# A two-layer hybrid decoder trunk on eight cores: attention's product as its own VectorE step, and attention tiles redistributed between two projections

### What does this kernel compute?

```python
SEQ, D_MODEL, D_FF, CONV_K, Q_BLOCK = 2048, 1024, 2816, 31, 128

def stick_breaking_attention(q, k, v):          # 8 heads of 64
    for i in range(s // Q_BLOCK):
        z = jnp.einsum("bhqd,bhkd->bhqk", qb, kb).astype(jnp.float32) * scale
        mask = s_pos < t_pos
        log_1m_beta = jnp.where(mask, -jax.nn.softplus(z), 0.0)
        log_beta = -jax.nn.softplus(-z)
        log_a = log_beta + lax.cumsum(log_1m_beta, axis=3, reverse=True) - log_1m_beta
        a = jnp.where(mask, jnp.exp(log_a), 0.0)
        outs.append(jnp.einsum("bhqk,bhkd->bhqd", a.astype(vb.dtype), vb))
...
        h = rmsnorm(x, g_ffn[l])
        up = causal_dwconv(h @ w_up[l], ffn_conv_w[l], ffn_conv_b[l])
        gate, val = jnp.split(up, 2, axis=-1)
        x = x + (jax.nn.silu(gate) * val) @ w_down[l]
```

### What does the change do?

Three things change in the order of the steps. The product `e * f` leaves the step `sa` and becomes a step `mu` of its own, which comes after the clamp and after at most one filler operation. A filler is half of a convolution tap, or, in the down projection, one of the 8 scalings `n1s` of the next panel's norm. The taps and scalings that follow a tile's step are gathered ahead of it in `todo`, and the first of them is used as filler. The tiles placed in the down projection go from 28 to 18 for the panels with 32 tiles (`i + 1` = 1 and 5), so that the up projection gets 14 in place of 4; the other panels keep 16, 28 and 28.

```diff
-    def slot_steps(i, n):
+    def slot_steps(i, n, fill=()):
         add("sa", i, n)
+        for f in fill:
+            add(*f)
+        add("mu", i, n)
         if n >= 2 and slot(i, n - 2)[4]:
             add("ao", i, slot(i, n - 2)[0])
...
-        n_dn = min(ns, 28)
+        n_dn = (16, 18, 28, 28)[ns // 16 - 1] if ns else 0
         n_up = ns - n_dn
...
         for u in range(44):
             add("up", i, u)
+            todo = []
+            while a is not None and done_k < 31 and 12 + (k_up - 12) * (u + 1) // (37 if early else 44) > done_k:
+                todo += [("cv", a, done_k, 0), ("cv", a, done_k, 1)]
+                done_k += 1
             if n_up * (u + 1) // 44 > done_s:
-                slot_steps(a, done_s)
+                slot_steps(a, done_s, todo[:1])
+                todo = todo[1:]
                 add("ue", i, u)
                 add("sb", a, done_s)
                 done_s += 1
             else:
                 add("ue", i, u)
-            while a is not None and done_k < 31 and 12 + (k_up - 12) * (u + 1) // (37 if early else 44) > done_k:
-                add("cv", a, done_k)
-                done_k += 1
+            for f in todo:
+                add(*f)
...
+            todo = []
+            while a is not None and done_k < 31 and k_up + (31 - k_up) * (n + 1) // 13 > done_k:
+                todo += [("cv", a, done_k, 0), ("cv", a, done_k, 1)]
+                done_k += 1
+            if x is not None and 4 <= n < 12:
+                todo.append(("n1s", x, n - 4))
             if n < 28 and a is not None and n_dn * (n + 1) // 28 > done_s - n_up:
-                slot_steps(a, done_s)
+                slot_steps(a, done_s, todo[:1])
+                todo = todo[1:]
                 add("sb", a, done_s)
                 done_s += 1
             if a is not None and n in (28, 29):
                 slot_steps(a, ns + n - 28)
-            while a is not None and done_k < 31 and k_up + (31 - k_up) * (n + 1) // 13 > done_k:
-                add("cv", a, done_k)
-                done_k += 1
+            for f in todo:
+                add(*f)
...
-                elif 4 <= n < 12:
-                    add("n1s", x, n - 4)
...
                         e.tensor_scalar_min(out=ee[g % 3][:, :, c0:512], in0=ee[g % 3][:, :, c0:512],
                                             scalar1=CLAMP).then_inc(sm["cp"], 1)
+                elif k == "mu":
+                    n = s[2]
                     if 1 <= n <= NSLOT[i]:
...
                 elif k == "cv":
                     t = s[2]
-                    for c in range(2):
+                    for c in range(2) if len(s) == 3 else s[3:]:
```

### Where does the old version spend its time?

How to read it: one execution, slowest core, us unless ns; L and a number is a source line. 1 busy time by engine, 2 the same in 40 slices (tenths; PEclk the granted TensorE clock), 3 DMA queues, 4 the chain that set the end, 5 groups by cost and what they waited for, 6 DMA issues and landing times.

```text
span 2384.0 us, 37691 instructions; the slowest of 8 cores (2365.4 to 2384.0 us)
## 1 busy us (share of the span) xinstructions
PE 2013.9 (84%) x9560; PEld 811.7 (34%) x9560; DVE 1568.5 (66%) x2422; ACT 1527.9 (64%) x2185; POOL 477.1 (20%) x497
## 2 busy tenths in 40 slices
PE   2769878988689988799888988899878998879898
PEld 1325322443224422234433533234222342223343
DVE  1757775588644878555886676658875487754583
ACT  1554667567776688894455466755768758879351
POOL 0010441013300033300241023111332102221032
PEclk9769999999889988899999999999999999889899
DMA  8628996645367444376686532235222351112443
GB/s 201 154 50 190 213 217 150 187 124 132 86 131 176 150 103 108 78 174 188 158 162 169 184 131 89 93 122 170 89 71 86 109 185 63 58 37 67 141 141 116
DMA packets 107051, 313.23 MB, mean 131 GB/s; under 512 B 12320, under 2 KB 13344, under 8 KB 106272
## 3 DMA queue, kind: packets, MB, share of 16 engines
q1 hardware_dynamic: 95904, 261.54, 33.8%
q0 software_dynamic: 10944, 49.29, 14.9%
HBM read 318.64 MB, written 66.06 MB: 161 GB/s over the span
## 4 chain that ended last, share of the span: by engine, by line
PE 50%; ACT 18%; DVE 14%; issue 13%; DMA 2%; POOL 1%; ACTq 1%; DVEq 0%; SPq 0%; POOLq 0%
PE ps L859 13%; PE ps L872 9%; PE ps L730 4%; ACT e L990 4%; PE ps L840 4%; PE ps L788 4%; ACT sp L1005 4%; PE ps L719 4%; DVE acc L1221 3%; ACT L889 3%; DVE e L1191 3%; ACT f L996 2%; PE ps L798 2%; PE ps L779 2%; PE ps L767 2%
## 5 line engine op out<-in xcount | busy, mean ns | idle before, releaser
L859 PE MATMUL ps<-hT,W 128*128 128x512 bf16 x2816 | 668.3, 392 | 92.7 <-DVE G L1266 61.5
L859 PEld LDWEIGHTS ps<-hT,W 128*128 128x128 bf16 x2816 | 270.2, 100 | 457.0 <-issue 181.5
L1005 ACT ACTIVATE sp<-e 128x1024 f16<-128x1024 bf16 (+2 forms) x320 | 296.8, 927 | 142.4 <-DVE e L1191 140.1
L1191 DVE TENSOR_SCALAR e<-e 128x1024 bf16<-128x1024 bf16 (+2 forms) x320 | 168.7, 527 | 284.0 <-ACT e L990 283.3
L872 PE MATMUL ps<-actb,W 128*128 128x512 bf16 x1408 | 354.3, 392 | 0.9 <-POOL actb L635 0.9
L990 ACT ACTIVATE e<-ps 128x1024 bf16<-128x1024 f32 (+2 forms) x320 | 285.1, 891 | 104.6 <-PE ps L772 56.6
L1221 DVE SCALAR_TENSOR_TENSOR acc<-hc,pv,acc 128x512 f32<-128x512 f32 x480 | 351.6, 785 | 0.0
L1198 DVE TENSOR_TENSOR f<-e,f 128x1024 bf16<-128x1024 bf16 (+2 forms) x320 | 221.5, 692 | 133.6 <-ACT f L996 130.5
L996 ACT ACTIVATE f<-ps 128x1024 bf16<-128x1024 f32 (+2 forms) x320 | 286.2, 894 | 29.7 <-PE ps L788 27.1
L635 POOL TENSOR_TENSOR actb<-G,V 128x1024 bf16<-128x1024 f32 x88 | 207.6, 2377 | 305.4 <-ACT G L1091 305.3
L788 PE MATMUL ps<-sp,chs 128*128 128x512 f16 (+3 forms) x640 | 183.4, 370 | 98.5 <-ACT sp L1005 96.3
(11 more groups left out here) (108 smaller groups left out, 2085.6 us busy)
## 6 DMA issues: line engine op xcount, KB each, us to landing
W<-wb SPq DMA_DIRECT2D x252, 512.0 KB, 3.5
W<-wb SPq DMA_DIRECT2D x112, 352.0 KB, 3.0
xr<-xs SPq DMA_DIRECT2D x96, 256.0 KB, 4.2
W<-w POOLq DMA_DIRECT2D x36, 512.0 KB, 12.3
xr<-x SPq DMA_DIRECT2D x72, 256.0 KB, 4.8
wb<-W SPq DMA_DIRECT2D x36, 512.0 KB, 10.6
wb<-w POOLq DMA_DIRECT2D x36, 512.0 KB, 8.3
xs<-X SPq DMA_DIRECT2D x32, 256.0 KB, 4.8
```

Source lines behind the costliest of these rows:

```text
L859: ins = e.matmul(ps[:, b, :], lhsT=wt[:, 256 * kk + c:256 * kk + c + 128], rhs=hT2[:, kk, :], start=kk == 0, stop=kk == 7)
L1005: e.activation(out=sp[g % 2][:, :, c0:512], in_=ee[g % 3][:, :, c0:512], func=AF.Ln, bias=1.0).then_inc(sm["ln"], 1)
L1191: e.tensor_scalar_min(out=ee[g % 3][:, :, c0:512], in0=ee[g % 3][:, :, c0:512], scalar1=CLAMP).then_inc(sm["cp"], 1)
```

### What were the times without the change?

| | us |
|---|---|
| time, median of 3 runs | 2390.44 (2387.67 to 2518.95) |
| profiled execution, its own time | 2385.54 |
| its span on the slowest core | 2384.0 (cores: 2365.4 to 2384.0) |
| TensorE busy | 2013.9 (84%) |
| VectorE busy | 1568.5 (66%) |
| ScalarE busy | 1527.9 (64%) |
| GpSimd busy | 477.1 (20%) |
| half of a convolution tap on VectorE (480 operations) | 351.6 in all, 785 ns each |
| TensorE's and ScalarE's waits for the product `e * f` | 10.0 and 4.8 in all |
| chain that ended last: TensorE, ScalarE, VectorE, issue | 50%, 18%, 14%, 13% |

### Faster or slower?

New time over old: 0.9949, so faster.

The kernel after takes 2377.67 us (median of 6 runs, 2376.25 to 2381.17) against 2390.45 us before. The ratio is 0.9949, 95% interval 0.9935 to 0.9962: 0.5% faster, within the 2% band. The die median went from 2378.8 us (before, in the runs of the first four experiments) to 2368.4 us; each is good to about 1 us. Busy times hardly moved.

The account below looks back on a forecast made before the run. The prediction took TensorE to bound the kernel over each panel's two projections, never alone, with ScalarE and VectorE as near rivals. It summed 2390 - 12 (tile move) - 6 (filler) to about 2372 us, range 2350 to 2393.

Parts of the forecast that it names:

- the larger term: 32-tile panels: 10 tiles each move from down to up projection, removing no work but using idle time better, -12 us.
- the idle of the down projection to fall by about 6 us in each panel, that of the up projection to stay: TensorE's idle in the 32-tile panels: about 6 us less per down projection, unchanged in the up projection, -12 us.
- the 25 us that 10 tiles cost ScalarE: 32-tile panels: 25 us of ScalarE work leaves the down projection, giving 86 us in the up projection, 60 in the down.
- The filler's term: Up projections with 20 and 36 tiles: 10 us of VectorE's second-exponential wait filled in each, under a sixth recovered, -6 us.
- where VectorE is busy under 60% of the time: Down projections: two of three waits for the second exponential have no filler or lie here, so they don't count.
- The late product: Behind the filler: the product comes some tenths of a us later; its readers waited only 10.0 and 4.8 us.
- The feared crowding: Strongest way to slower: 14 up-projection tiles crowd like 20 elsewhere, 10 us more idle per panel against 6 gained, 2397 us.

Follow-up runs that it names:

- the first four experiments: Kernel before with only the tile move, 1.0009; kernel after with the old split, 0.9967; with filler in up projections only, 1.0006; with 10 down-projection tiles, 0.9856.

### Why was the prediction right, and where its steps failed?

The prediction was 2372 us, 2350 to 2393, as the sum of two terms: 12 us from moving 10 attention tiles of each 32-tile panel out of the down projection, and 6 us from the filler, half a convolution tap or a scaling that VectorE does ahead of the product. The kernel took 2377.67 us, 0.51% or 12.8 us less than before, where 18 were forecast. The range held, but it held the time before as well; the larger term did not come, and the smaller one came out larger than forecast, so that the total is in part luck.

**Main cause of the outcome.** The filler is what made the kernel faster. With the product as a step of its own behind a filler and the old split of tiles, the ratio to the kernel before was 0.9967 (0.9949 to 0.9985); with the tiles moved and nothing else, it was 1.0009 (0.9992 to 1.0025). The same by the mean span of a die's four cores, as the median over the executions with a mean granted clock of 0.927 or more: 2378.8 us before, 2366.6 with the filler alone, 2374.3 with the move alone, 2368.4 with both. The filler alone reaches what both reach. The move is worth 0 to 5 us by itself and nothing on top of the filler.

**The failed step: "the idle of the down projection to fall by about 6 us in each panel, that of the up projection to stay".** The first half was nearly right: with the move alone TensorE's idle in the down projections fell by 4.6 and 3.8 us. The second half was wrong: it rose by 3.9 and 5.5 us in the up projections. The reasoning put the 25 us that 10 tiles cost ScalarE into a stretch with room for it and did not ask behind what each tile would queue. Two of the 14 tiles land right behind a pair of SiLUs, where one of the four had stood before. There ScalarE runs two SiLUs (2.01 us), a table load (1.28 us) and two exponentials (2.04 us) before it evicts the next projection group, and TensorE idles 4.54 and 4.97 us. With the same 14 tiles at odd groups, where none follows the SiLUs directly, the kernel took 2361.58 us (0.9892), and the up projections were 11.1 and 10.1 us shorter, 7.0 and 8.1 us of it as idle and the rest at a higher granted clock. Placed like this, the move is worth 18 us on top of the filler alone by the slowest core, and 14 us by the medians (2353.0 against 2366.6), where 12 were forecast. So the placement had taken it away. With 22 tiles at odd groups the kernel took 2353.93 us (0.9856), with the same 22 at even groups 2370.22 us (0.9924). In that pair the placement costs 16 us as well, but by the granted clock and hardly by the idle; why is open.

The Trainium skill, "ScalarE: Activation LUTs", section "What ACT_TABLE_LOAD costs", gives about 1283 ns for a table load and 1380 ns for a drain with it. This trace agrees on the first, with 1.28 us for the load; it shows no drain beside it, as the exponential began 0.01 us after the load and the load 0.02 us after the SiLUs.

**The filler's term: the right order of size, in part from another place.** The prediction looked for 6 us in the up projections with 20 and 36 tiles and wrote off the down projections, "where VectorE is busy under 60% of the time". The filler alone gave 7.9 us by the slowest core and 12 by the medians. With the filler taken out of the down projections, and only there, the ratio went from 0.9949 to 1.0006 (0.9982 to 1.0030) and the median from 2368.4 to 2371.0 us. How much sits there, those two numbers put differently; that part of it does, both say. The average hid that taps, scalings and tiles meet in the second quarter of the down projections with the 32-tile panels, where VectorE is busy 26.8 of 29.0 us; with the filler alone TensorE's idle in these quarters fell from 4.2 to 2.6 and from 4.6 to 3.6 us. Of the four up projections that the term was built on, those with 20 tiles gained nothing (147.0 to 146.8 us, 143.5 to 144.5 us), and those with 36 tiles were about 1.7 and 1.2 us shorter in the six kernels with the filler than in the two without. That is some 2 us net, where 6 were forecast.

**The late product did no harm that can be seen**, as forecast: with the filler alone TensorE's waits for the product went from 10.0 to 16.4 us in all, and the kernel was faster all the same. No run takes these waits away, so what they cost stays open.

**The feared crowding**, 14 tiles idling like the 20 of another panel, 10 us more in each and 2397 us, was half true. The idle of the two up projections rose, by 3.3 and 5.2 us, but not from the number of tiles: with the same 14 at odd groups it was 13.6 and 11.8 us, below the 17.3 and 14.7 us of the kernel before with its 4.

### What carries over to other kernels?

When work is moved between stages, ask of every piece what stands right ahead of it in the queue of each engine it uses. Here a burst of two SiLUs between two table loads, followed by the two exponentials of a tile, starved the matmuls of free banks for 4.5 to 5.0 us; one projection group evicted between them took most of that away (1.00 us). Averages of busy time over a stage give the room, not whether the room can be used: cut the stage into quarters before calling an engine idle. And when the slowest core's time hardly moves, run each part of the change alone: here one part brought the gain and the other hid a better kernel, 0.57% faster with the same tiles one group on at most.

### What did the runs show of the hardware?

A stretch's granted clock was worth more than its idle time here. The up projections with 22 tiles at odd groups had a clock of 0.994 and 0.984, with the tiles at even groups 0.921 and 0.920, and TensorE's idle was nearly the same, 12.3 against 13.8 us and 13.1 against 13.1 us. The up projections took 121.5 and 123.1 us at odd groups, 130.0 and 128.8 us at even ones. Both mix full rate and half rate (2.4 and 1.2 GHz). What in the even order brings the clock down was not settled.

The clamp on VectorE took 1.76 us at 1412.44, where 0.42 to 0.43 us is usual, while GpSimd's two products ran from 1409.25 to 1413.92. That fits the Trainium skill, "SBUF — State Buffer", section "SBUF: two separate sides": a VectorE instruction in a mode that uses two ports and a GpSimd instruction share a pair of ports, and whichever starts first holds it for the whole instruction. The trace agrees, as the clamp ended 0.28 us after GpSimd's second product. With the 22 tiles at even groups a clamp of half the width, 0.28 us elsewhere, took 2.05 us at 1420.69 and ended 0.15 us after GpSimd's products (1417.93 to 1422.59). A burst of SiLUs thus delayed the tile behind it twice, once on ScalarE and once through the GpSimd products that it sets off.
